# An encoder trunk on eight cores: the SwiGLU gate/up product as seven block products per 1024 positions, down in one accumulation, norms dealt out

## The diff under test

Gate and up are computed per hidden tile for 1024 positions, as the product of a 2 x 2 matrix of weight blocks (gate and up by the two halves of the contraction: the even channel tiles and the odd ones) and a 2 x 2 matrix of h blocks (the same halves by two tiles of 512 positions). Seven products of four matmuls give it, in place of eight. Their operands are sums of blocks: VectorE makes three bfloat16 sums and one overwritten block of the weights per hidden tile (`wsum`), and three sums of h and one overwritten block per 1024 positions (`hs`). Results are joined in PSUM: ScalarE copies the first product into a bank onto which later matmuls accumulate with `start=False` (`fa`), and VectorE writes two sums of a bank and a copy of the fifth product into the other two banks (`fb`, `fc`). The FFN is walked twice, once per 1024 positions, so weights of gate, up and down are loaded twice. Down is one sum of 22 matmuls. The sums of squares run over all 8 channel tiles, with one statistics matmul, and the pieces of the norms ("jobs") are put between the steps of the FFN and of the mixer's first projection.

```diff
+oHS = oV
+oWS = (oHS + 12288, oS + 8192, oHS + 15360 + NFC * 2048)
+oA = oHS + 15360
+oSQ = oS
+oNT = oWS[2] + 3072
+assert oNT + 2048 <= oS
+assert oA >= oHS + 12288 + 3072 and oWS[2] + 3072 <= oS and oWS[1] + 3072 <= T_RS
...
+def norm_jobs(n, t, ring="nt"):
+
+    jobs = [[("st", n, t)]] + [[("ap", n, t, dc, ring)] for dc in range(DC)]
+    if n[1] == 6:
+        jobs.append([("store", n, t)] + ([("xload", n[0] + 1, t)] if n[0] + 1 < NB else []))
+    return jobs
+
+
+def fresh_jobs(n, t):
+    return sq_jobs(n, t) + norm_jobs(n, t)
+
+
+def ahead(after, fc):
+    p, pr, _ = after
+    return "wsum", (p, pr, fc)
+
+
+def ffn_walk(p, pr, n, nn, jobs, mods, many, after):
+    jobs = list(jobs)
+    lots = len(jobs) > 60
+    squares = len(jobs) <= 2 * NFC
+
+    def some(k):
+        for _ in range(min(k, len(jobs))):
+            yield from jobs.pop(0)
+
+    def q(fc):
+        return p, pr, fc
+
+    def down(dc, ti, j0, j1):
+        yield "down", p, pr, nn, dc, ti, j0, j1
+        if j1 == NFC and squares:
+            t = 2 * pr + ti
+            yield "sq", nn, t, dc
+            if ti == 1 and dc > 0:
+                yield "sa", nn, 2 * pr, dc
+            if ti == 0 and dc > 1:
+                yield "sa", nn, 2 * pr + 1, dc - 1
+
     spread = 0
-
-    def after():
-        nonlocal spread
+    for fc in range(NFC):
+        yield "fa", q(fc)
+        if fc > 0:
+            yield "fc", q(fc - 1)
+        yield from some(1 + lots)
+        yield "fb", q(fc)
+        if fc > 0:
+            yield "fd", q(fc - 1)
+        if fc + 2 < NFC:
+            yield "wsum", q(fc + 2)
+        yield from some(1)
         spread += many
-        while spread >= 26:
-            spread -= 26
+        while spread >= NFC:
+            spread -= NFC
             yield from mods()
-
-    for t in range(TT):
-        for j in range(NHEAD):
-            yield "blk", p, n, j, j, t
-            if fresh:
-                yield from fresh_walk(n, t, j)
-            elif t == 0 and j == 0:
-                yield "sa", n, 3, 7
-            elif t == 0 and j == 3:
-                yield from norm_walk(n, 3)
-    for fc in range(NHEAD, GF):
-        for t in range(TT):
-            yield "blk", p, n, fc, fc, t
-        if fc - NHEAD < 4:
-            yield "lwall", p, 2 * (fc - NHEAD)
-            yield "lwall", p, 2 * (fc - NHEAD) + 1
-        yield from after()
-    for dc in range(DC):
-        for t in range(TT):
-            yield "down", p, nn, 0, dc, t
-        yield from after()
-    for fc in range(GF, 2 * GF):
-        for t in range(TT):
-            yield "blk", p, n, fc, fc - GF, t
-        yield from after()
-    for t in range(TT):
-        for dc in range(DC):
-            yield "down", p, nn, 1, dc, t
-            yield from tail_walk(nn, t, dc)
-
-
-def mixer_walk(m, n, nn):
+    yield from down(0, 0, 0, 10)
+    yield "fc", q(NFC - 1)
+    yield from down(0, 0, 10, 20)
+    yield "fd", q(NFC - 1)
+    yield from down(0, 1, 0, 20)
+    yield from down(0, 0, 20, NFC)
+    yield from down(0, 1, 20, NFC)
+    for dc in range(1, DC):
+        for ti in range(2):
+            yield from down(dc, ti, 0, NFC)
+            yield from some(3)
+        if dc == 4:
+            while jobs:
+                yield from some(1)
+            if after:
+                yield "hs", after[0], after[2], after[1]
+        if after and dc == 6:
+            yield ahead(after, 0)
+    if squares:
+        yield "sa", nn, 2 * pr + 1, DC - 1
+    if after:
+        yield ahead(after, 1)
...
+    elif what == "fa":
+        ps.take_with_seeded(("k", ix[0]), ("e", ix[0]), ("f", ix[0]))
+        tmp.take(("s5", ix[0]))
+    elif what == "fb":
+        tmp.take(("sg1", ix[0]))
+    elif what == "fc":
+        tmp.take(("sg2", ix[0]))
...
-    def blk(self, p, n, fc, j, t):
+        pe.wait_ge(*k.on("ss", n, t))
+        self.mm(k.bank("st", n, t), k.cst(1), k.ss(n, t), True, True).then_inc(
+            *k.inc("pe_tile", ("mm", "st", n, t), ("free", "ss", n, t)))
+
+    def onto(self, out, lhsT, rhs, last):
+
+        return self.pe.matmul(out, lhsT=lhsT, rhs=rhs, start=False, stop=last, skip_group_check=True)
+
+    def fa(self, q):
         pe, k = self.pe, self.k
-        w = k.wgu(p, fc)
-        pe.wait_ge(*k.on("w", "gu", p, fc))
-        for h, name in ((0, "pg"), (1, "pu")):
-            self.room(name, p, fc, t)
-            ps = k.bank(name, p, fc, t)
-            for dc in range(DC):
-                if h == 0 and fc == 0:
-                    pe.wait_ge(*k.on("h", n, t, dc))
-                x = self.mm(ps, w[:, h, dc, :], k.H(dc, t), dc == 0, dc == DC - 1)
-            if h == 0:
-                x.then_inc(*self.tile("pg", p, fc, t))
-            elif t < TT - 1:
-                x.then_inc(*self.tile("pu", p, fc, t))
-            else:
-                x.then_inc(*k.inc("pe_tile", ("mm", "pu", p, fc, t), ("free", "w", "gu", p, fc)))
-
-    def down(self, p, nn, g, dc, t):
+        p, pr, fc = q
+        pe.wait_ge(*k.on("wsum", q))
+        if fc == 0:
+            pe.wait_ge(*k.on("hs", p, pr, 3))
+        self.room("e", q)
+        ps, w = k.bank("e", q), k.wgu(q, 0)
+        for kp in range(KP):
+            x = self.mm(ps, w[:, kp * 128:kp * 128 + 128], k.H(2 * kp, 2 * pr), kp == 0, kp == KP - 1)
+        x.then_inc(*self.tile("e1", q))
+        self.room("f", q)
+        ps, w = k.bank("f", q), k.wsum(q, 0)
+        for kp in range(KP):
+            x = self.mm(ps, w[:, kp * 128:kp * 128 + 128], k.H(2 * kp, 2 * pr + 1), kp == 0, kp == KP - 1)
+        x.then_inc(*self.tile("f5", q))
+
+    def fb(self, q):
         pe, k = self.pe, self.k
-        if g == 0:
-            w = k.wd(p, dc)
-            pe.wait_ge(*k.on("w", "wd", p, dc))
-        else:
-            w = k.wall(dc)
-            pe.wait_ge(*k.on("wall", p, dc))
-        pe.wait_ge(*k.on("a", p, GF * (g + 1) - 1, t))
-        self.room("py", p, g, dc, t)
-        ps = k.bank("py", p, g, dc, t)
-        for j in range(GF):
-            x = self.mm(ps, w[:, j, :], k.abuf(j, t), j == 0, j == GF - 1)
-        if g == 0 and t == TT - 1:
-            x.then_inc(*k.inc("pe_tile", ("mm", "py", p, g, dc, t), ("free", "w", "wd", p, dc)))
-        else:
-            x.then_inc(*self.tile("py", p, g, dc, t))
+        p, pr, fc = q
+        pe.wait_ge(*k.on("seed", q))
+        ps, w = k.bank("e", q), k.wgu(q, 1)
+        for kp in range(KP):
+            x = self.onto(ps, w[:, kp * 128:kp * 128 + 128], k.H(2 * kp + 1, 2 * pr), kp == KP - 1)
+        x.then_inc(*self.tile("e2", q))
+        ps, w = k.bank("k", q), k.wsum(q, 1)
+        for kp in range(KP):
+            x = self.onto(ps, w[:, kp * 128:kp * 128 + 128], k.hsum(0, kp), kp == KP - 1)
+        x.then_inc(*self.tile("k6", q))
+
+    def fc(self, q):
+        pe, k = self.pe, self.k
+        p, pr, fc = q
+        pe.wait_ge(*k.on("fadd", q))
+        ps, w = k.bank("k", q), k.wgu(q, 2)
+        for kp in range(KP):
+            x = self.onto(ps, w[:, kp * 128:kp * 128 + 128], k.hsum(1, kp), kp == KP - 1)
+        x.then_inc(*self.tile("k7", q))
+        ps, w = k.bank("f", q), k.wsum(q, 2)
+        for kp in range(KP):
+            x = self.onto(ps, w[:, kp * 128:kp * 128 + 128], k.H(2 * kp + 1, 2 * pr + 1), kp == KP - 1)
+        x.then_inc(*k.inc("pe_tile", ("mm", "f3", q), ("free", "ws", q)))
+
+    def fd(self, q):
+        pe, k = self.pe, self.k
+        pe.wait_ge(*k.on("c22", q))
+        ps, w = k.bank("k", q), k.wgu(q, 3)
+        for kp in range(KP):
+            x = self.onto(ps, w[:, kp * 128:kp * 128 + 128], k.hsum(2, kp), kp == KP - 1)
+        x.then_inc(*k.inc("pe_tile", ("mm", "k4", q), ("free", "w", "gu") + q))
+
+    def down(self, p, pr, nn, dc, ti, j0, j1):
+        pe, k = self.pe, self.k
+        if j0 == 0:
+            self.room("py", p, pr, dc, ti)
+        if dc == 0:
+            pe.wait_ge(*k.on("a", (p, pr, j1 - 1), ti))
+        ps = k.bank("py", p, pr, dc, ti)
+        for j in range(j0, j1):
+            g = j // GF
+            if j == j0 or j == GF:
+                pe.wait_ge(*k.on("w", "wd", p, pr, g, dc))
+            x = self.mm(ps, k.wd(p, pr, g, dc)[:, j % GF, :], k.abuf(j, ti), j == 0, j == NFC - 1)
+        if j1 == NFC and ti == 1:
+            x.then_inc(*k.inc("pe_tile", ("mm", "py", p, pr, dc, ti), ("free", "w", "wd", p, pr, 0, dc),
+                              ("free", "w", "wd", p, pr, 1, dc)))
+        elif j1 == NFC:
+            x.then_inc(*self.tile("py", p, pr, dc, ti))
 
...
+    def fa(self, q):
         act, k = self.act, self.k
-        self.room("tmp", "sg", p, fc, t)
-        act.wait_ge(*k.on("mm", "pg", p, fc, t))
-        self.fn(k.tmp("sg", p, fc, t), k.bank("pg", p, fc, t), AF.Silu).then_inc(
-            *k.inc("act_gate", ("sg", p, fc, t), ("free", "ps", "pg", p, fc, t)))
+        self.room("ps", "k", q)
+        act.wait_ge(*k.on("mm", "e1", q))
+        self.fn(k.bank("k", q), k.bank("e", q), AF.Copy).then_inc(*k.inc("act_seed", ("seed", q)))
```

(256 more changed lines are left out.)

167 lines of the change are left out of this document (69 added, 98 removed).

## What the kernel has to compute

```python
D_MODEL = 1024; BATCH = 16; SEQ = 2048; DEPTH = 2; D_FF = 2816

def swiglu(h, w_gate, w_up, w_down):
    return (jax.nn.silu(h @ w_gate) * (h @ w_up)) @ w_down

for l in range(DEPTH):
    mod = c_act @ w_mod[l] + b_mod[l]
    (sh1, sc1, g1, sh2, sc2, g2, sh3, sc3, g3) = jnp.split(mod, 9, axis=-1)
    h = modulate(rms_norm(x, ffn1_norm_g[l]), sh1, sc1)
    x = x + 0.5 * g1[:, None, :] * swiglu(h, ffn1_w_gate[l], ffn1_w_up[l], ffn1_w_down[l])
    h = modulate(rms_norm(x, mix_norm_g[l]), sh2, sc2)
    x = x + g2[:, None, :] * token_mixing(h, ...)   # Fourier, short conv, Conformer, gates, W_o
    h = modulate(rms_norm(x, ffn2_norm_g[l]), sh3, sc3)
    x = x + 0.5 * g3[:, None, :] * swiglu(h, ffn2_w_gate[l], ffn2_w_up[l], ffn2_w_down[l])
return modulate(rms_norm(x, final_norm_g), f_shift, f_scale)
```

## Baseline

| | |
|---|---|
| time, median of 3 runs | 6069.07 us (6066.43 to 7049.79) |
| profiled execution, span of the slowest core | 6629.4 us |
| core 5 in that execution, span | 6058.5 us, granted clock 0.986 |
| TensorE, VectorE, ScalarE, GpSimd busy on the slowest core | 97%, 38%, 26%, 7% |
| matmuls on the slowest core | 28908 |
| TensorE share of the chain that ended last | 93% |
| moved by DMA queues on the slowest core | 310.26 MB |

### One profiled run, no edit

One profiled execution on the slowest core, in us unless ns is written; L12 is line 12 of the kernel. 1 busy time (PEld: TensorE's weight loads), 2 busy tenths in 40 slices (PEclk: granted clock), 3 DMA queues, 4 the chain that ended last, 5 costly groups with the idle time before them and its releaser, 6 DMA issues.

```text
span 6629.4 us, 82971 instructions; the slowest of 8 cores (6058.3 to 6629.4 us)
## 1 busy us (share of the span) xinstructions
PE 6455.4 (97%) x28908; PEld 2814.2 (42%) x28908; DVE 2486.7 (38%) x3810; ACT 1714.0 (26%) x2673; POOL 469.4 (7%) x708
## 2 busy tenths in 40 slices
PE   6999999999999999999999899899999999899998
PEld 2444444444444444444443344444444444444444
DVE  3214524512232165244114324635424225635324
ACT  4013322410220133223013403332303213323303
POOL 0000100000000001000000000200000000200000
PEclk8888788888888887888888999999999999999999
DMA  5431212143223302131213321223221220223221
GB/s 113 81 67 28 41 28 51 20 68 60 42 42 70 64 17 40 32 51 20 46 34 89 71 41 20 41 42 57 42 42 23 50 44 14 47 40 52 46 41 55
DMA packets 105466, 310.26 MB, mean 47 GB/s; under 512 B 11120, under 2 KB 11376, under 8 KB 105072
## 3 DMA queue, kind: packets, MB, share of 16 engines
q0 software_dynamic: 86400, 269.52, 23.8%
q1 hardware_dynamic: 18672, 35.43, 1.7%
HBM read 549.23 MB, written 16.78 MB: 85 GB/s over the span
## 4 chain that ended last, share of the span: by engine, by line
PE 93%; DVE 2%; ACT 2%; issue 2%; DMA 1%; SPq 0%; DVEq 0%; ACTq 0%; POOL 0%; POOLq 0%
PE ps L737 93%; ACT arena L1039 2%; DVE arena L1226 1%; DMA arena<-xT 1%; DVE arena L1223 1%; ACT L1038 0%; DMA arena<-wmodt 0%; DVE arena L1232 0%; DVE arena L1443 0%; SPq L1676 0%; DVE arena L1356 0%; DVEq L1220 0%; DVEq L1431 0%; POOL arena L1570 0%; DVEq L1430 0%
## 5 line engine op out<-in xcount | busy, mean ns | idle before, releaser
L737 PE MATMUL ps<-arena 128*128 128x512 bf16 (+2 forms) x28908 | 6455.4, 390 | 161.5 <-DVE arena L1232 58.1
L737 PEld LDWEIGHTS ps<-arena 128*128 128x128 bf16 x28908 | 2814.2, 103 | 3802.2 <-issue 2272.6
L1223 DVE TENSOR_TENSOR arena<-arena,ps 128x512 bf16<-128x512 f32 (+4 forms) x1408 | 932.4, 669 | 3113.1 <-PE ps L737 2895.0
L1039 ACT ACTIVATE arena<-ps 128x512 f32<-128x512 f32 (+1 forms) x960 | 557.7, 588 | 3289.6 <-PE ps L737 3288.0
L1039 ACT ACTIVATE arena<-arena 128x512 f32<-128x512 f32 (+4 forms) x1177 | 741.1, 661 | 707.7 <-DVE arena L1226 531.2
L1226 DVE SCALAR_TENSOR_TENSOR arena<-ps,arena 128x512 f32<-128x512 f32 x656 | 486.4, 748 | 751.7 <-PE ps L737 749.5
L1039 ACT ACTIVATE arena<-ps,arena 128x512 f32<-128x512 f32 x440 | 301.9, 686 | 857.9 <-PE ps L737 855.4
L1223 DVE TENSOR_TENSOR arena<-arena 128x512 f32<-128x512 f32 (+2 forms) x672 | 468.3, 697 | 92.9 <-DVE arena L1223 49.8
L1226 DVE SCALAR_TENSOR_TENSOR arena<-arena 128x512 f32<-128x512 f32 (+1 forms) x526 | 352.3, 733 | 110.8 <-ACT arena L1039 110.0
L1570 POOL DMA_DIRECT2D arena<-wgu x176 | 93.4, 531 | 2381.4 <-PE ps L737 2379.4
L1356 DVE STREAM_TRANSPOSE arena<-arena 128x512 bf16<-128x512 bf16 x80 | 160.2, 2077 | 7.0 <-DVE arena L1339 0.7
(11 more groups left out here) (21 smaller groups left out, 127.6 us busy)
## 6 DMA issues: line engine op xcount, KB each, us to landing
arena<-wgu POOLq DMA_DIRECT2D x176, 512.0 KB, 5.5
arena<-wd POOLq DMA_DIRECT2D x128, 352.0 KB, 7.6
arena<-wmodt POOLq DMA_DIRECT2D x80, 512.0 KB, 6.7
arena<-wmg POOLq DMA_DIRECT2D x64, 384.0 KB, 4.5
arena<-xT SPq DMA_DIRECT2D x64, 256.0 KB, 8.9
outT<-arena SPq DMA_DIRECT2D x16, 1024.0 KB, 4.4
arena<-wmf POOLq DMA_DIRECT2D x32, 416.0 KB, 6.0
arena<-wconf POOLq DMA_DIRECT2D x16, 512.0 KB, 5.8
```

Of the source, the lines that this page charges most:

```text
L737: return self.pe.matmul(out, lhsT=lhsT, rhs=rhs, start=start, stop=stop)
L1039: return self.act.activation(out=out, in_=in_, func=func, **kw)
L1223: return self.dve.tensor_tensor(out=out, in0=in0, in1=in1, op=op)
```

## Forecast, written ahead of the run

The prediction took TensorE to bound the kernel. From 6069 us it subtracted 303, 12 and 45 and added 115 for losses, giving 5824; as several chains must hold, it said 5835 us, between 5755 and 5960.

## On the chip

The edit cost 13.1% of the run time.

The changed kernel is slower: 1.131 times the time of before, with a 95% interval of 1.129 to 1.134. It took 6858.59 and 6869.62 us (mean 6864), against about 6067 us for the kernel before. Times are compared here between executions in which no die ran at a lowered clock; in the profiled execution that holds for cores 4 to 7, so the rows are those of core 6 (span 6837.4 us), as those of before were of core 5 (6058.5 us).

A forecast was written before the change was run, and what follows sets the result against it.

The forecast's parts named there:

- 60 us on the stretches in which the conditioning weights are loaded: Where conditioning weights load too: 60 us lost, as gate/up weights come twice as often, 512 KB per 6 us.
- slots are free a block or so ahead: Weight loads during conditioning: slots were taken to come free about one block early, a block lasting 6.0 us.
- the sum: Whole kernel: 6069 - 303 - 12 - 45 + 115 = 5824 us, stated as 5835 us.
- every matmul at 215 ns: TensorE in the FFNs: 215 ns per matmul at granted clock 1.00, so 1408 fewer matmuls save 303 us.
- ScalarE's seeds: Seeds on ScalarE: 25 us lost to its statistics, with table loads ahead of seeds.
- VectorE's overruns: FFN blocks: 30 us lost where VectorE's work overruns the 6.0 us block.
- VectorE nearly full: FFN blocks: VectorE goes from a quarter busy to nearly full, eight operations taking 4.4 to 5.5 us plus norm pieces.
- The counting: FFN blocks and statistics: 1408 fewer matmuls give 303 us; one summing matmul less in 56 statistics gives 12 us.
- Dealing out the norms: Border between sequences, losing about 23 us, and other short waits: dealing out the norms may return 45 us.
- The named way to the slower side: Blocks with two norm pieces: bf16 additions at 0.69 us need 7.0 us of VectorE against 6.0, ending at 6110 us.

## Review

### Why the prediction was wrong

The forecast was 5835 us, faster; the kernel took 6864 us, and slower had been given a chance of 0.05.

**The main cause is that the ring of five weight slots came free for a conditioning load only when TensorE already needed it.** The forecast put 60 us on the stretches in which the conditioning weights are loaded, on the premise that slots are free a block or so ahead. That premise is the step that failed. When gate and up are walked twice, a block of 28 matmuls lasts 6 us, and its weights stay in use from the weight sums, two blocks ahead, to its last product. Conditioning loads take their turn in the same ring. For 61 of the 71 conditioning steps from the tenth on, the slot was freed by the very product behind which the step stands, with no matmul in between. TensorE waited at exactly these 61 steps, 436.5 us in all: each load was issued 0.3 to 3.8 us after TensorE had run dry and took 6.2 us to land (median). At the other ten steps the load had a block of 28 matmuls ahead of it, as the forecast assumed for all, and TensorE waited at most 0.05 us. With the start of the kernel, the waits for conditioning loads come to 462.5 us in the changed kernel, 21.0 us before.

With these loads left out, the kernel took 6115 us. With all of them there, in a slot of their own and issued at least a block ahead, it took 6159 us (two hidden tiles were stored over two others to find the room, so its output is not right). In the shared ring it took 6864 us. That is 705 us with the same bytes, so neither the traffic nor the small matmuls cost them. The slot of their own adds a sixth place and the earlier issue together. Whether the lead alone would do, with each conditioning step put a block later in the ring of five, was not tried. A slot that a conditioning load takes is also missing to the gate/up weights behind it: VectorE waited 343.9 us for those, 52.0 us with the conditioning loads left out.

**The clock was left out of the sum.** The forecast counted every matmul at 215 ns, the distance at full clock. In the first FFN TensorE stood still 46 times in the 758 us from 90 us on, and the granted clock there was 0.80 (0.99 before, and 0.99 again with the loads left out), that is, TensorE ran part of the time at 1.2 and not at 2.4 GHz. Over core 6's whole span it was 0.925 against 0.986. The span is 779 us longer (6837 less 6058): the matmuls saved take 315 us off, the added waits put 867 us on (1067 less 200), and 227 us are left that are no wait. The slower matmuls after a wait are part of it. The 24 matmuls that open with a conditioning step took 2.29 us with no wait ahead of them and 3.6 to 4.0 us after each of the 61 waits; at up to 1.7 us each that is an estimated 100 us. The rest of the 227 us was not measured apart. The Trainium skill, page "TensorE: Matmul & The Clock Gate", section "HAM oscillation — how this bites in real kernels", tells of a kernel that stands still for DMA between groups of matmuls and is slowed down a second time by the clock; the 0.80 here agrees.

**ScalarE's seeds were mis-sized.** The prediction gave 25 us for statistics with table loads ahead of a seed copy; TensorE waited 254.9 us for seeds. The reason was another: the seed copy stood behind a norm activation in ScalarE's program, and that activation waited for VectorE's half of the same norm piece. Moving that one piece of work ahead of the products took 176 us off the time (6864 to 6688 us) and the wait to 11.0 us, with the table loads untouched.

**VectorE's overruns were mis-sized too.** The estimate was 30 us. With the conditioning loads in a slot of their own and the norm piece ahead of the products (two hidden tiles were then read twice by down, the matmuls were all there), the kernel took 6006.5 us, and TensorE still waits 216.8 us for the lines of VectorE's additions and products (188.3 and 28.5), against 56.5 us before. All its waits add up to 387 us, against 200 us before, and the clock is 0.980 and not 0.986. So even that kernel gains 61 us (6067.4 less 6006.5) and not the 315 us of the matmuls saved. A part, some 17 us, is the start: in its first 90 us TensorE is busy 18 us instead of 35, as two position tiles' norms and sums now precede the first block. The forecast had VectorE nearly full; in that kernel's first FFN, from 90 us on, it was busy 251 of 480 us. How the rest divides between late weight sums and banks not yet free was not tried.

**What held.** The counting: 1408 matmuls in the FFNs and 56 in the statistics went away (27450 of 28908 remain, six new ones included). Dealing out the norms helped at the border of the sequences: a mixer and two FFNs with the border took 18 us more than without it (1508 less 1490), before 46 us more (1517 less 1471). The named way to the slower side, bf16 additions at the full 0.69 us, did not happen: a weight sum took 0.40 us. The Trainium skill, page "VectorE: DVE Perf Modes", section "The perf-mode tier table", states 1224 ns for a bfloat16 `tensor_tensor` of 2048 elements; the trace has 1224 ns for the sums of h. The loss came through waits, not through the length of operations.

### What to carry to other kernels

When loads of several purposes share a ring, walk the list of steps and count, for each load, the work between the release of its slot and its use, and compare it with the landing time: here there was none for 61 of 71 loads, against 6.2 us of landing, and TensorE waited 436.5 us for them; at the ten with a block of 6 us ahead it did not wait. A matmul saved is worth 215 ns only while nothing interrupts TensorE, since here the matmuls after a wait were slower too. Deal out side work ahead of what the critical chain needs next, not just into idle time: on an engine that works in order, a piece that itself waits for another engine holds up everything behind it.

### What the runs showed of the hardware

The granted clock was 0.80 in a stretch where TensorE stood still about 8 us at each of 25 conditioning steps, and 0.97 and 0.99 in the first 458 us of it once most of these waits were gone. It did not follow the stalls everywhere: in the first 90 us TensorE was busy 17.7 us in the changed kernel and 18.5 us in the one with a slot of their own for the conditioning loads and the earlier norm piece, and the clock was 0.66 in the one and 1.00 in the other. ScalarE copied 512 columns from PSUM to PSUM in 581 ns, and VectorE added a bank and an SBUF tile into PSUM in 696 ns, the same as into SBUF (690 ns).
